# Expert stage: a step's diagonals signalled once, and a dot in front of an addition signalled with it

**Trace summary.** One profiled execution on the slowest core, in us unless ns is written; L12 is line 12 of the kernel. 1 busy time (PEld: TensorE's weight loads), 2 busy tenths in 40 slices (PEclk: granted clock), 3 DMA queues, 4 the chain that ended last, 5 costly groups with the idle time before them and its releaser, 6 DMA issues.

```text
span 3895.3 us, 41004 instructions
## 1 busy us (share of the span) xinstructions
PE 3100.8 (80%) x14720; PEld 2240.7 (58%) x14720; DVE 2679.4 (69%) x4716; ACT 1231.7 (32%) x1807; POOL 1061.8 (27%) x1133
## 2 busy tenths in 40 slices
PE   8999999999999999999999944444448965444445
PEld 7897888968887688897886731111114661111111
DVE  6655676666764667664764688777784588778776
ACT  5444444344542444444442321111111231111110
POOL 2000000000000000000000266666662056666666
PEclk9999999999999999999999977666779987667777
DMA  6634565435554446562563399999998279999998
GB/s 214 210 120 147 194 199 189 174 114 195 185 186 141 141 162 199 187 222 81 180 206 120 132 352 367 372 371 375 363 366 312 79 267 371 372 373 369 359 379 314
DMA packets 413639, 940.74 MB, mean 242 GB/s; under 512 B 24688, under 2 KB 209552, under 8 KB 413472
## 3 DMA queue, kind: packets, MB, share of 16 engines
q0 software_dynamic: 150800, 547.19, 37.2%
q1 hardware_dynamic: 260784, 389.57, 29.7%
q10 hardware_dynamic: 1888, 1.84, 0.1%
HBM read 937.45 MB, written 1.05 MB: 241 GB/s over the span
## 4 chain that ended last, share of the span: by engine, by line
PE 57%; DVE 27%; issue 8%; another core or an unknown queue 5%; POOL 2%; DMA 1%; ACT 1%; DVEq 0%; POOLq 0%; ACTq 0%; SPq 0%
PE pair L949 16%; DVE wide_ring L2457 9%; PE pair L955 8%; DVE pair L2496 6%; PE pair L718 5%; PE pair L719 5%; PE pair L720 5%; PE pair L791 4%; PE pair L812 4%; DVE deep_ring L2457 2%; PE pair L799 1%; POOL wide_ring L2636 1%; DVE wide_lo L1738 1%; PE pair L922 1%
## 5 line engine op out<-in xcount | busy, mean ns | idle before, releaser
L1359 PE MATMUL pair<-wide_ring,arena 128*128 128x512 f32 x824 | 545.0, 808 | 554.0 <-DMA wide_ring<-in_peer_v,pk_idx 213.7
L1738 DVE TENSOR_TENSOR wide_lo<-wide_ring,wide_hi 128x2048 fp32r<-128x2048 f32 x228 | 522.5, 2292 | 397.2 <-ACT wide_hi L1454 391.8
L1359 PEld LDWEIGHTS pair<-wide_ring,arena 128*128 128x128 f32 x824 | 190.3, 249 | 903.9 <-issue 734.0
L2615 POOL TENSOR_TENSOR small<-small,minus_half 128x2 f32<-128x2 f32 (+2 forms) x29 | 25.2, 870 | 2321.5 <-DVE small L1888 1667.8
L949 PE MATMUL pair<-x_both,wide_hi 128*128 128x512 f32 x2688 | 639.8, 390 | 0.0
L1454 ACT ACTIVATE wide_hi<-wide_ring 128x2048 fp32r<-128x2048 f32 x228 | 434.7, 1912 | 489.1 <-DMA wide_ring<-in_ffn_w_gate_up 308.7
L949 PEld LDWEIGHTS pair<-x_both,wide_hi 128*128 128x128 f32 x2688 | 498.5, 188 | 99.5
L2457 DVE CUSTOM_DVE_ANT_0 wide_ring<-wide_ring,pair 128x1024 f32<-128x1024 f32 x404 | 488.1, 1215 | 19.9 <-issue 15.8
L2636 POOL DMA_INDIRECT wide_ring<-in_peer_u,pk_idx x404 | 395.6, 979 | 215.5 <-issue 109.2
L2636 POOL DMA_INDIRECT wide_ring<-in_peer_v,pk_idx x412 | 396.0, 961 | 169.0 <-issue 113.8
L955 PEld LDWEIGHTS pair<-x_both,wide_lo 128*128 128x128 f32 x2688 | 344.6, 191 | 13.1
(11 more groups left out here) (346 smaller groups left out, 5430.1 us busy)
## 6 DMA issues: line engine op xcount, KB each, us to landing
wide_ring<-in_ffn_w_gate_up SPq DMA_DIRECT2D x174, 1024.0 KB, 9.5
deep_ring<-in_ffn_w_down SPq DMA_DIRECT2D x88, 1024.0 KB, 5.0
wide_ring<-in_sb_w_qkv SPq DMA_DIRECT2D x12, 2048.0 KB, 12.6
wide_ring<-in_w_in SPq DMA_DIRECT2D x12, 2048.0 KB, 9.6
wide_ring<-in_peer_w_q SPq DMA_DIRECT2D x8, 2048.0 KB, 14.0
wide_ring<-in_moba_w_qkv SPq DMA_DIRECT2D x6, 2048.0 KB, 12.2
deep_ring<-in_sb_w_o SPq DMA_DIRECT2D x8, 1024.0 KB, 7.5
deep_ring<-in_w_out SPq DMA_DIRECT2D x8, 1024.0 KB, 7.7
```

The costliest lines, as they stand in the source:

```text
L1359: ins = mm(acc[t][h][:, :], pk_diag[:, s % 2, k], row_at(ph, row)[:, h * 512:(h + 1) * 512], start=first, stop=last, skip_group_check=True)
L1738: V.tensor_tensor(wide_lo[:, split_at(ph, j)], half_panel(ph, wide_ring[:, slot], j), wide_hi[:, split_at(ph, j)].bitcast(F32), ALU.subtra ...
```

**Starting point.**

| what | value |
|---|---|
| median of three runs | 3897.0 us |
| the profiled execution | 3897.03 us, span 3895.3 us |
| 3420 to 3800 us (second expert stage): DVE busy in 3420-3600, 3600-3800 | 147.18 of 180, 151.29 of 200 us |
| the same: DMA share, GB/s | 0.96 and 368, 0.97 and 370 |
| the same: granted TensorE clock | 0.70, 0.74 |
| gathers in 3420-3800 | 267 (108 + 107 + 26 + 26) |

**Computes.**

```python
ub = jnp.take(u, eb, axis=0)                       # eb: the picked experts
hb = jax.nn.gelu(jnp.einsum('tkd,td->tk', ub, xb), approximate=False)
vb = jnp.take(v, eb, axis=0)
return jnp.einsum('tk,tkd->td', gb * hb, vb)       # gb: softmax gates
```

**Change tried.** ScalarE raises `diag_made` once for a step, with the eighth diagonal, and TensorE and DVE wait for that count. A dot whose next row in the order is an addition on DVE no longer raises `row_used`; the addition's count stands for both, and the gather that waits for the dot's slot waits for that count. These are the dots of even rows while `u` and `v` alternate, 116 in a layer. Work and order on every engine are unchanged.

```diff
+def on_vector(row):
+    return row[0] == "u" or row[2] not in on_tensor(row[1])
+
 def count_rows():
-    used, mixed, after = 0, 0, {}
-    for table, step, n in ROWS:
-        if table == "v" and n in on_tensor(step):
+    used, mixed, after, silent = 0, 0, {}, set()
+    for row, following in zip(ROWS, ROWS[1:] + [None]):
+        if not on_vector(row):
             mixed += 1
-            after[table, step, n] = ("row_mixed", mixed)
+            after[row] = ("row_mixed", mixed)
+        elif following is not None and following[0] == "v" and on_vector(following):
+            after[row] = ("row_used", used + 1)
+            silent.add(row)
         else:
             used += 1
-            after[table, step, n] = ("row_used", used)
-    return used, mixed, after
+            after[row] = ("row_used", used)
+    return used, mixed, after, silent
...
-                        made += 1
-                        pe.wait_ge(S["diag_made"], ROWS_MIXED * i + made)
+                        pe.wait_ge(S["diag_made"], STEPS * i + s + 1)
...
                     for k, n in enumerate(on_tensor(s)):
-                        A_(pk_diag[:, s % 2, k], ident[:], ACT.Copy,
-                           scale=pk_coef[:, s % 2, n:n + 1]).then_inc(S["diag_made"], 1)
+                        ins = A_(pk_diag[:, s % 2, k], ident[:], ACT.Copy, scale=pk_coef[:, s % 2, n:n + 1])
+                    ins.then_inc(S["diag_made"], 1)
...
-                    V.tensor_tensor_reduce(out=row_at(ph, row), in0=row_at(ph, row), in1=pair[1 + s // PK_HEADS][:],
-                                           scale=1.0, scalar=0.0, op0=ALU.mult, op1=ALU.add,
-                                           accum_out=pk_dot[:, s % 2, n:n + 1]).then_inc(S["row_used"], 1)
+                    ins = V.tensor_tensor_reduce(out=row_at(ph, row), in0=row_at(ph, row),
+                                                 in1=pair[1 + s // PK_HEADS][:], scale=1.0, scalar=0.0,
+                                                 op0=ALU.mult, op1=ALU.add, accum_out=pk_dot[:, s % 2, n:n + 1])
+                    if ("u", s, n) not in ROW_SILENT:
+                        ins.then_inc(S["row_used"], 1)
...
-                        dve.wait_ge(S["diag_made"],
-                                    ROWS_MIXED * i + ROW_AFTER["v", s - 2, on_tensor(s - 2)[-1]][1])
+                        dve.wait_ge(S["diag_made"], STEPS * i + s - 1)
```

More of the change, by code:

```diff
@@ L95 @@
 ROWS = order_of_rows()
+def on_vector(row):
+    return row[0] == "u" or row[2] not in on_tensor(row[1])
 def count_rows():
-    used, mixed, after = 0, 0, {}
-    for table, step, n in ROWS:
-        if table == "v" and n in on_tensor(step):
+    used, mixed, after, silent = 0, 0, {}, set()
+    for row, following in zip(ROWS, ROWS[1:] + [None]):
+        if not on_vector(row):
             mixed += 1
-            after[table, step, n] = ("row_mixed", mixed)
+            after[row] = ("row_mixed", mixed)
+        elif following is not None and following[0] == "v" and on_vector(following):
+            after[row] = ("row_used", used + 1)
+            silent.add(row)
         else:
             used += 1
-            after[table, step, n] = ("row_used", used)
-    return used, mixed, after
-ROWS_USED, ROWS_MIXED, ROW_AFTER = count_rows()
+            after[row] = ("row_used", used)
+    return used, mixed, after, silent
+ROWS_USED, ROWS_MIXED, ROW_AFTER, ROW_SILENT = count_rows()
 ROW_NUMBER = {row: k for k, row in enumerate(ROWS)}
@@ L1344, in product_keys @@
                 key_scores(PK_HEADS - 1)
-                made = 0
                 for s in range(STEPS):
```

**Outcome.** Run time stayed within half a per cent, up by 0.31%.

| | before | after |
|---|---|---|
| median of 20 runs each | 3896.54 us (3891.46 to 3901.98) | 3909.24 us (3897.77 to 3917.41) |
| ratio | | 1.0031, 95% interval 1.0022 to 1.0040 |
| span of the profiled execution | 3895.3 us | 3915.5 us |
| PE / DVE / ACT / POOL busy | 3100.8 / 2679.4 / 1231.7 / 1061.8 us | 3094.1 / 2678.3 / 1231.3 / 1064.3 us |

The change costs 12.7 us, or 0.31%. No engine's busy time grows but POOL's, by 2.5 us; the number of instructions is 41004 in both.

A forecast was written before the change was run, and what follows sets the result against it. The prediction took POOL's gathers, held up by a full ring awaiting DVE's releases, as the limit where the change acts. Late releases cost at most about 64 us, about a sixth kept, 10 us: 3907 us, range 3890 to 3932.

The forecast's parts named there:

- the slot of every even dot is handed back later: Expert stage's row ring: each even dot's slot waits for the addition behind it, 1.28 us, holding up POOL's gathers.
- Nothing won on DVE: DVE's dots: dropping signals gains nothing, since neighbouring instructions already follow without a gap for the signal.
- The other way out: DVE's signals: 0.05 us each, unseen in the rows; 232 fewer give 12 us, 3885 us; faster by over 0.2%: 0.18.
- TensorE's later start: Diagonals' single signal: TensorE starts some 2 us later in a step, counted as nothing because it works ahead of DVE.
- and for a pause if one falls between the two: Even dots' slots: release also waits out any DVE pause between dot and addition; no separate size given.
- The sum: POOL's gathers: about half of 26 waits, 1.28 us each, are 17 us; 3.8 times as many gathers, at most about 64 us.
- about a sixth: Whole expert stage: POOL finds later rows released already, so most of the loss is given back and 10 us kept.

**Why the prediction was right, and which term was only luckily sized.**

**The cause.** The change merges counts: a dot in front of an addition raises none of its own, and a step's diagonals raise one. It is slower because the slot of every even dot is handed back later: with the addition behind it, and not with the dot. With only that moved in POOL's wait, and every signal and all of DVE's work left as they were, the kernel took 1.0030 times as long (1.0020 to 1.0040), against 1.0031 (1.0022 to 1.0040) for the whole change. The prediction said slower, 3907 us, for this reason; 3909.24 us was measured.

**Nothing won on DVE.** The prediction saw no price of a signal in the rows. The runs show none: with the dots silent the ratio was 1.0038 (1.0024 to 1.0051), and with all signals kept but the same late release 1.0030 (1.0020 to 1.0040). The other way out that it named, 0.05 us for each of 232 signals and 3885 us, did not happen.

**The diagonals cost nothing.** The prediction counted TensorE's later start as nothing, since TensorE runs ahead of DVE. With the diagonals counted once a step and nothing else changed, TensorE's idle time put down to ScalarE grew from 194.1 to 312.4 us, its other waits shrank by nearly as much, and the ratio was 0.9995 (0.9986 to 1.0004).

**The pause.** The prediction had the slot wait for the addition, "and for a pause if one falls between the two". The first part is what the trace shows, the second is not: in the holds told here the dot's own count came no sooner than the end of the pause that followed the dot. After a pause of 4.15 us POOL went on 0.26 us behind the pause's end before the change, and 1.94 us behind it after, one pick (0.40 us) and one addition (1.27 us) later. From 2300 to 2875 and from 3240 to 3765 us, the middle of both layers, the trace of before has 21 holds of POOL of 2 us or more in which a pause of DVE of 1.8 us or more ended; 10 of them ended 0.26 to 0.27 us behind the pause, though the dot that POOL waited for had ended 2 us or more before. After the change 2 of 28 did so, and 9 ended 1.94 to 1.95 us behind it. Not every hold is of this kind: of the 21 before, 11 were longer, six of them 2.34 to 2.35 us.

**The size.** The sum took 26 waits of POOL for DVE from a stretch of 380 us, half of them 1.28 us longer, times 3.8 for the whole stage, which is 64 us, and kept "about a sixth", since POOL would find later slots free. The trace bears out the 64 us and the giving back, but not how the 64 us came about. Gathers come in one fixed order, so the slot that each refills is known. POOL's idle time beyond the usual 0.3 us a gather was 82 us at even dots' slots and 76 us at all others before, 142 and 33 us after: 59 us more, and 43 us given back, 33 of them at the additions' slots, which now come free together with the dots'. But the waits at even dots' slots did not each grow by 1.28 us; there were more of them, 39 of over 1 us where there had been 24, and their mean went from 3.6 to 3.9 us. The prediction's 26 also missed waits of the same kind that the profile calls "remote", 7 of them at even dots' slots in its stretch. The factor of a sixth was a guess, and that it met the time is luck: in the two profiled executions 17 of the 59 us were kept, more than a quarter; by the medians, 12.7 us are a fifth of 64.

A price for each late slot, which the sum supposes, fell with the other runs: with the release late by one row more the ratio was 1.0039 (1.0026 to 1.0052) and not about 1.006; with the late release in the dots of the first half of a step alone 1.0034 (1.0022 to 1.0047), and in those of the second half alone 1.0013 (1.0004 to 1.0022). The rows bear on the difference of the halves: before the change 23 of the 24 waits of over 1 us at even dots' slots were at dots 0 to 6, where DVE's pauses stand.

**What stays open.** Why a longer delay did not double the loss isn't settled. With the release two rows late POOL stood no longer at even dots' slots than with one (125 and 129 us, with all signals kept). In the runs with a late release DVE's pauses move: with the release two rows late they stand mostly in front of the picks behind dots 4 and 5, no longer behind dot 2, so the delay and the pauses are not independent.

**What to carry to other kernels.**

A count that stands for two pieces of work hands the first one's buffer back with the second. Where a ring is full and its producer is held by releases, ask what lies between the two at the places where the producer already stands still: here a pick and an addition, 1.67 us. Merging the counts saved nothing measurable here and cost 0.3%. A count for a batch can be harmless where its consumer runs ahead: eight diagonals in one count moved 118 us of TensorE's idle time to ScalarE's account, and no loss was measured.

**What the runs showed of the hardware.**

The views don't show what ends DVE's long pauses. In the traces they recur in most steps, last 2 to 7 us, stand in front of small pick instructions, most of which wait for nothing but the count of the pick before, and often follow some instructions spaced 1.1 to 1.3 us apart. The trace's record of the counts says a little more: ahead of the pick that began at 3377.07 us in the trace of before, the count it waited for is dated 3377.04 us, though the pick that raises it had ended at 3370.31. It is so, within 0.03 us, ahead of 19 of the 20 pauses of 3 us or more in the middle of both layers, 4.9 to 9.6 us after the pick's end. By this record DVE stood because counts of its own instructions came late, and the dot's count for POOL came late with them. Why they did isn't shown.

In the kernel before, each of the 21 holds of POOL had begun when DVE went on, up to 4.4 us earlier: DVE resumed after POOL had fallen still. The Trainium skill, "SBUF — State Buffer", says under "SBUF: two separate sides" that VectorE, for some of its operations, and GpSimd take turns at a pair of ports, which the one that starts first keeps for its whole instruction, and in the box there on the "DVE blocks DMA" trap that GpSimd cannot write the descriptors of its transfers while VectorE runs an operation in a 2-port mode. The order of events in the holds would suit such a lock, with VectorE as the one that stands, but no run here separates it from other causes. And 12 of the 33 pauses of 2 us or more there ended with no hold of POOL of that length under way, as at 2406.57 us, where POOL's gathers went on 0.30 us apart. What makes the counts late wasn't tried.
